# One core, two transformer-like blocks: all buffers placed anew in a partition, two of three state-space passes swapped

## The chip, the cores and the metric

One core of one Trainium2 chip. The time is device microseconds of one execution; before the change the median of three runs is 2079.72 us (2077.73 to 2080.58). Everything is float32 at the interface, batch 1, 256 tokens, model width 1024.

## What is computed

Two blocks in a row, each of depth 2. The first: an attention layer (differential attention in layer 0, dilated attention in layer 1), a cross attention to a memory `mem` of 256 tokens, and a gated network with a short convolution, each followed by a layer norm. The second: a bidirectional state-space layer on a context and on the tokens, then a convolution module, each followed by a gated network; scales and shifts come from conditioning vectors. Cut to what the change touches:

```python
x = layer_norm(ALPHA * x + diff_attention(x, ...))          # layer 1: dilated_attention
x = layer_norm(ALPHA * x + memory_cross_attention(x, mem, w_q, w_kv, w_o))
x = layer_norm(ALPHA * x + conv_glu(x, w_in, conv_w, conv_b, w_out))   # hidden width 2816
...
zxbcdt = h @ w_in                        # state-space mixer: context and tokens, 2 x 256 rows
y = rmsnorm(scan(...) * silu(z)); out = y @ w_out
h = h + g * swiglu(modulate(rmsnorm(h), shift, scale), ffn_w_in, ffn_w_out)
```

Nearly all of the arithmetic is the product of 256 rows of activations with a large weight matrix.

## The kernel before

**Split products.** A float32 matrix product is done as three fp32r products. A weight slab W is cut into a high half wh (rounded to fp32r) and a low half wl = W − wh, and so is the activation. TensorE adds wh·hi, wl·hi and wh·lo in one PSUM bank; below that is "a triple". A matmul has a stationary operand of 128x128, which a weight load (PEld) brings in, and a moving operand of 256 or 512 columns, which streams.

**Slabs.** Weights come from DRAM in slabs of 128 x 2048 floats (1 MB) into a ring of four slots (`ring`), issued in one fixed order on SP's queue. ACT writes the high half of each half slab into `w_hi` (L2807), POOL subtracts and writes the low half over the ring's own slot (`w_lo`, L2218). SP refills a slot when TensorE has begun a later slab (`slab_begun`); ACT waits for the DMA, POOL for ACT (`hi_ready`), TensorE for POOL (`lo_ready`). In the input slabs of the first block's network (stages f0 and f1) every second slab is a conditioning slab that TensorE reads unsplit (L1940), and POOL writes the network slab's low half into the neighbouring slot of `w_hi` instead.

**The products**, with the lines the prediction uses:
- `col_T_half` (L1710, L1712, L1714): weights stationary, activations stream, 256 columns. On `x_hi`, `x_lo` (queries, keys, networks) and on the memory's `m_hi`, `m_lo`. One slab is 16 triples.
- `col_N_split` (L1742, L1744, L1745): activations stationary, weights stream, 256 columns. On x and on m (values).
- `rows_split` (L1765): activations stationary, weights stream, 512 columns, two matmuls for each stationary operand, so a unit of six. On the networks' hidden layer (`h_hi`, `h_lo`) and, for attention outputs, on x.
- `half` (L1312, L1314, L1315): the state-space input, weights stationary in half slabs (`w_half` and `w_lo`), `s_hi`, `s_lo` stream, 512 columns (context and tokens) or 256 (tokens alone). Its order is wh·hi, wh·lo, wl·hi.
- L1534: the state-space output (`yT_hi`, `yT_lo` stationary, `w_swo` and `w_lo` stream, 512 columns).
Transposes, scores and the scan itself are plain f32 matmuls. All engines run programs written out by hand in one order, tied by semaphores; nothing plans at run time.

**Places.** A partition's bytes are taken in the order of the allocations; a large tile `arena` of 112 KiB is cut anew for each stage by `cut(at, ...)`, and the fp32r halves are further names for bytes in it (`part(name, offset, ...)`). Worked out from the sizes, in KiB from the first buffer:

| tile | before | after |
|---|---|---|
| ring = w_lo | 0 to 32 | 175.8 to 207.8 |
| w_hi | 175.8 to 207.8 | 143.8 to 175.8 |
| x_hi | 167.8 to 175.8 | 0 to 8 |
| x_lo | 62.5 to 70.5 | 8 to 16 |
| m_hi, m_lo | 119.8 to 135.8 | 40 to 56 |
| h_hi, h_lo | 95.8 to 139.8 | 16 to 60 |
| s_hi | 151.8 to 167.8 | 72 to 88 |
| s_lo | 40 to 56 | 127.8 to 143.8 |
| w_half (six of 4 KiB) | 143.8 to 151.8, 167.8 to 183.8 | 64 to 72, 0 to 8, 143.8 to 151.8 |
| yT_hi | 95.8 to 111.8 | 16 to 32 |
| yT_lo | 167.8 to 183.8 | 0 to 8, 143.8 to 151.8 |
| w_swo | 135.8 to 167.8 | 56 to 88 |
| x (residual) | 32 to 40 | 88 to 96 |

Of the kernel before, what the change touches and what calls it, by code (L numbers as in the profile page):

```python
# [30 lines left out]
P = 128  # L31
D = 1024
T = 256
NT = T // P
# [145 lines left out]
def build(nc, slabs, x_in, xT_in, memT_in, ctx_in, pt_in, row_in, ln_in, wdt_in, out):  # L180
    with ExitStack() as ctx:
# [25 lines left out]
        xT = xt2[:, :, T:2 * T]  # L207
        sideT = xt2[:, :, 0:T]
# [4 lines left out]
        tri_at = aligned()  # L213
        tri = sb("tri", [P, 4, NT, T])
# [7 lines left out]
        arena_at = aligned()  # L222
        arena = sb("arena", [P, 28672])

        def cut(at, *dims):
            n = int(np.prod(dims))
            assert at + n <= 28672, (at, dims)
            v = arena[:, at:at + n]
# [54 lines left out]
        gS = cut(18432, 6, 1024)  # L283
# [23 lines left out]
        m_hi = part("m_hi", arena_at + 4 * 6144, KC, T)  # L307
        m_lo = part("m_lo", arena_at + 4 * 8192, KC, T)
        h_hi = part("h_hi", arena_at, FC, T)
        h_lo = part("h_lo", arena_at + 4 * FC * T, FC, T)  # L310
# [26 lines left out]
        s_hi = part("s_hi", arena_at + 4 * 14336, 2, KC, T)  # L337
        s_lo = part("s_lo", xt2_at, KC, 2 * T)
        w_half = [part(f"w_half{at}", arena_at + 4 * at, KC, P)
                  for at in (12288, 13312, 18432, 19456, 20480, 21504)]  # L340
        yT_hi = part("yT_hi", arena_at, 16, T)
        yT_lo = part("yT_lo", arena_at + 4 * 18432, 16, T)
        w_swo = [part(f"w_swo{at}", arena_at + 4 * at, SLAB) for at in (10240, 12288, 14336, 16384)]
# [21 lines left out]
        acT = part("acT", arena_at + 4 * 28032, T)  # L365
# [3 lines left out]
        pair_sum = part("pair_sum", arena_at + 4 * 28480, 64)  # L369
# [135 lines left out]
        def more_vector(v, L, step, network, split_x, by_chunks, norm_stats, norm_scale):  # L505
# [348 lines left out]
            def split_y(g):  # L854

                v.wait_ge(S["y_hi"], L.took("y_hi"))
                snw = PT["snw"].start + 2 * g
                for c in range(2):
                    ins = v.scalar_tensor_tensor(
                        out=yT_lo[:, 2 * g + c, :], in0=ring_y[g % 2][:, c, :],  # L860
                        scalar=pt[:, snw + c:snw + c + 1], in1=yT_hi[:, 2 * g + c, :].bitcast(F32),
                        op0=ALU.mult, op1=ALU.subtract)
# [400 lines left out]
        def more_tensor(pe, L, free_of, frees, fill, slab, begun, col_T, col_T_split, col_N, rows,  # L1263
# [40 lines left out]
            def half(c, dst, hi_, lo_, new, waits=None):  # L1304

                if new:
                    pe.wait_ge(S["lo_ready"], L.took("lo_ready"))
                wh, wl = half_of(c), half_slab(w_lo, c)
                for k in range(KC):
                    if waits and k % 2 == 0:  # L1310
                        pe.wait_ge(S[waits], L.took(waits))
                    ins = pe.matmul(dst, wh[:, k, :], hi_(k), start=(k == 0), stop=False)  # L1312
                    begun(ins, k == 0 and c % 2 == 0 and waits != "c_split" and (c >= 4 or not new))
                    pe.matmul(dst, wh[:, k, :], lo_(k), start=False, stop=False)  # L1314
                    ins = pe.matmul(dst, wl[:, k, :], hi_(k), start=False, stop=(k == KC - 1))  # L1315
                return ins
# [206 lines left out]
            def swo_tile(j, tt, ks, hs, begins):  # L1523
# [5 lines left out]
                for k in ks:  # L1529
                    sh, sl = yT_hi[:, 2 * j + k, t], yT_lo[:, 2 * j + k, t]  # L1530
# [91 lines left out]
        def _(pe):  # L1622
# [467 lines left out]
            def weights_to_keys(k, hh):  # L2090
# [3 lines left out]
                for j in range(4):  # L2094
# [3 lines left out]
                    for tt in range(NT):  # L2098
                        ins = pe.transpose(bank[b][:, (j % 2) * T + tt * P:(j % 2) * T + (tt + 1) * P],
                                           gS[:, s, tt * 512 + j * P:tt * 512 + (j + 1) * P],  # L2100
# [231 lines left out]
        def _(v):  # L2332
# [349 lines left out]
            for q in range(DIL_HEADS // 2 + 1):  # L2682
                if q < DIL_HEADS // 2:
                    for hh in range(2):
                        slope = 2.0 ** (-8.0 * (2 * q + hh + 1) / DIL_HEADS)
                        i = 4 * (q % 2) + 2 * hh
                        for tt in range(NT):
# [3 lines left out]
                                out=gS[:, 2 * (q % 3) + hh, tt * 512:(tt + 1) * 512],  # L2691
# [7 lines left out]
                if q > 0:  # L2699
                    for hh in range(2):  # L2700
# [3 lines left out]
                        for tt in range(NT):  # L2704
                            part = gS[:, 2 * ((q - 1) % 3) + hh, tt * 512:(tt + 1) * 512]
# [19 lines left out]
        def _(a):  # L2725
# [272 lines left out]
            for q in range(pairs + 3):  # L2998
                for hh in range(2):
                    if q < pairs:  # L3000
# [3 lines left out]
                        for tt in range(NT):  # L3004
                            part = gS[:, 2 * (q % 3) + hh, tt * 512:(tt + 1) * 512]
# [108 lines left out]
```

## Time and profile before

| | |
|---|---|
| median of 3 runs | 2079.72 us (2077.73 to 2080.58) |
| profiled execution | span 2073.7 us from the first to the last instruction; its own time is not listed |
| PE, PEld | 1929.1 us busy (93%), 1704.5 us (82%), 13629 matmuls |
| DVE, ACT, POOL | 1045.7 us (50%), 999.0 us (48%), 1254.0 us (60%) |
| chain that ended last | PE 72%, DVE 14%, ACT 6%, POOL 4%, issue 2%, DMA 2% |
| DMA | 342.30 MB, 165 GB/s on average |

Times are microseconds unless marked ns. PE is TensorE's matmul, PEld its weight load, which the page shows beside the matmul before it; DVE, ACT and POOL are VectorE, ScalarE and GpSimd, SP issues DMAs. L1710 is line 1710 of the kernel. In a group's row stand line, engine, operation, out<-in tiles, shapes and count, then busy time, the mean ns of one, and the idle time before it with what ended it. Matmuls are pipelined: one's row begins before the row of the one ahead has ended, so durations add up to more than the time and the distance of starts is the rate. The granted clock is TensorE's, as a share of 2.4 GHz.

### The profile page before, as it was taken

Reading aid. Unit: us, or ns where it says so; the run is one execution under the profiler, and the core shown is the slowest. Engines: PE = TensorE matmul, PEld = TensorE weight load, DVE = VectorE, ACT = ScalarE, POOL = GpSimd, SP = SyncE. Lnnn points to the kernel's source line nnn. Section 1 sums busy time; section 2 is a strip of 40 time slices with the busy share of each in tenths; the row PEclk is TensorE's granted clock in tenths of the full one; section 3 lists DMA queues with packets and bytes.
Section 4 is the critical chain, followed back from the end, with each engine's and each line's share of the span. In section 5 each row is a group of like instructions: output and inputs, shape, how many; then the busy total and the mean of one; then the engine's idle time right before and its main releaser. Section 6 shows DMA issues by size and latency. Waiting matters only on the chain.

```text
span 2073.7 us, 34083 instructions
## 1 busy us (share of the span) xinstructions
PE 1929.1 (93%) x13629; PEld 1704.5 (82%) x13629; DVE 1045.7 (50%) x1524; ACT 999.0 (48%) x1726; POOL 1254.0 (60%) x583
## 2 busy tenths in 40 slices
PE   7999999998999989989999899898879999998997
PEld 7889788987999866868988788876669987958996
DVE  4473336633610173146666655688665533855631
ACT  4554344543444473435543444378745545525542
POOL 8767466687888504546788334200468886327895
PEclk9999999999999999999999899999989999989999
DMA  6335368764555404357763122221234554324552
GB/s 259 141 141 185 113 248 309 306 262 162 184 192 191 145 1 174 151 203 305 310 260 144 64 79 102 81 82 62 82 132 182 182 186 149 113 82 153 193 188 104
DMA packets 49217, 342.30 MB, mean 165 GB/s; under 512 B 5264, under 2 KB 7312, under 8 KB 8144
## 3 DMA queue, kind: packets, MB, share of 16 engines
q1 hardware_dynamic: 47440, 331.02, 43.5%
q0 software_dynamic: 1664, 9.70, 1.2%
q8 instruction: 80, 1.31, 0.3%
q14 instruction: 33, 0.27, 0.0%
HBM read 339.65 MB, written 1.05 MB: 164 GB/s over the span
## 4 chain that ended last, share of the span: by engine, by line
PE 72%; DVE 14%; ACT 6%; POOL 4%; issue 2%; DMA 2%; DVEq 0%; SPq 0%; ACTq 0%; POOLq 0%
PE bank L1710 13%; PE bank L1714 12%; PE bank L1712 12%; PE bank L1765 12%; POOL w_lo L2218 2%; PE bank L1940 2%; PE bank L1815 2%; PE bank L1312 2%; PE bank L1314 2%; PE bank L1315 2%; PE bank L1745 2%; PE bank L1744 2%; PE bank L1742 2%; ACT arena L1146 2%; DMA ring<-slabs_dram 2%
## 5 line engine op out<-in xcount | busy, mean ns | idle before, releaser
L2218 POOL TENSOR_TENSOR w_lo<-ring,w_hi 128x1024 fp32r<-128x1024 f32 x360 | 875.6, 2458 | 294.6 <-ACT w_hi L2807 294.3
L1710 PE MATMUL bank<-x_hi,w_hi 128*128 128x256 f32 x2176 | 616.6, 283 | 19.0 <-POOL w_lo L2218 14.7
L1714 PE MATMUL bank<-x_lo,w_hi 128*128 128x256 f32 x2176 | 618.0, 284 | 0.0
L2807 ACT ACTIVATE w_hi<-ring 128x1024 fp32r<-128x1024 f32 x448 | 448.8, 1052 | 334.3 <-DMA ring<-slabs_dram 326.9
L1710 PEld LDWEIGHTS bank<-x_hi,w_hi 128*128 128x128 f32 x2176 | 414.0, 190 | 38.8 <-issue 36.9
L1714 PEld LDWEIGHTS bank<-x_lo,w_hi 128*128 128x128 f32 x2176 | 413.1, 190 | 0.0
L1712 PE MATMUL bank<-x_hi,w_lo 128*128 128x256 f32 x1472 | 412.3, 280 | 0.0
L1712 PEld LDWEIGHTS bank<-x_hi,w_lo 128*128 128x128 f32 x1472 | 280.5, 191 | 0.0
L2218 POOL TENSOR_TENSOR w_hi<-ring,w_hi 128x1024 fp32r<-128x1024 f32 x88 | 208.9, 2397 | 105.0 <-ACT w_hi L2807 105.0
L2731 ACT ACTIVATE arena<-bank 128x512 f32<-128x512 f32 (+1 forms) x178 | 98.0, 563 | 284.4 <-PE bank L1714 191.3
L1712 PE MATMUL bank<-x_hi,w_hi 128*128 128x256 f32 x704 | 197.8, 281 | 0.0
L416 POOL TENSOR_TENSOR w_lo<-ring,w_half 128x1024 fp32r<-128x1024 f32 x32 | 77.1, 2417 | 112.3 <-ACT w_half L1033 112.2
L1712 PEld LDWEIGHTS bank<-x_hi,w_hi 128*128 128x128 f32 x704 | 133.5, 190 | 0.0
L729 DVE SCALAR_TENSOR_TENSOR arena<-bank,pt,arena 128x508 f32<-128x508 f32 (+3 forms) x128 | 87.2, 682 | 60.0 <-ACT arena L1048 56.4
L1765 PE MATMUL bank<-w_hi,h_hi 128*128 128x512 f32 x352 | 111.8, 394 | 3.8 <-POOL w_lo L2218 1.6
L1765 PE MATMUL bank<-w_lo,h_hi 128*128 128x512 f32 x352 | 111.3, 394 | 0.0
L1765 PE MATMUL bank<-w_hi,h_lo 128*128 128x512 f32 x352 | 111.0, 393 | 0.0
L2438 DVE TENSOR_TENSOR h_lo<-arena,h_hi 128x256 f32 (+1 forms) x44 | 90.5, 2057 | 33.3 <-ACT h_hi L2889 33.3
L1312 PE MATMUL bank<-s_hi,w_half 128*128 128x512 f32 (+1 forms) x288 | 104.6, 363 | 2.0 <-DVE s_lo L661 1.9
L2415 DVE TENSOR_TENSOR h_lo<-arena,h_hi 128x256 f32 (+1 forms) x44 | 101.5, 2308 | 5.0
L1314 PE MATMUL bank<-s_lo,w_half 128*128 128x512 f32 (+1 forms) x288 | 101.8, 353 | 0.0
L1315 PE MATMUL bank<-s_hi,w_lo 128*128 128x512 f32 (+1 forms) x288 | 101.8, 353 | 0.0
(350 smaller groups left out, 3538.5 us busy)
## 6 DMA issues: line engine op xcount, KB each, us to landing
ring<-slabs_dram SPq DMA_DIRECT2D x308, 1024.0 KB, 4.8
lnrow<-ln_dram POOLq DMA_DIRECT2D x6, 1024.0 KB, 5.4
arena<-slabs_dram SPq DMA_DIRECT2D x4, 1024.0 KB, 8.2
xt<-xT_dram SPq DMA_DIRECT2D x1, 1024.0 KB, 5.7
xt<-memT_dram SPq DMA_DIRECT2D x1, 1024.0 KB, 11.8
x<-x_dram SPq DMA_DIRECT2D x1, 1024.0 KB, 13.6
arena<-ctx_dram POOLq DMA_DIRECT2D x1, 1024.0 KB, 6.0
lnrow<-ln_dram POOLq DMA_DIRECT2D x2, 512.0 KB, 4.8
```

Of the source, the lines that this page charges most:

```text
L1312: ins = pe.matmul(dst, wh[:, k, :], hi_(k), start=(k == 0), stop=False)
L1314: pe.matmul(dst, wh[:, k, :], lo_(k), start=False, stop=False)
L1315: ins = pe.matmul(dst, wl[:, k, :], hi_(k), start=False, stop=(k == KC - 1))
L1710: ins = pe.matmul(dst, wh[:, k, c], src[0][:, k, :], start=(k == 0), stop=False)
L1712: ins = pe.matmul(dst, wl[:, k, c], src[0][:, k, :], start=False, stop=False)
L1714: ins = pe.matmul(dst, wh[:, k, c], src[1][:, k, :], start=False, stop=(k == KC - 1))
L1765: ins = pe.matmul(bank[2 * tt + h][:, :], st, w[:, k, h * 512:(h + 1) * 512], start=(first and n == 0), stop=(end and n == 2))
L2218: pool.tensor_tensor(dst[:, c], ring[:, s, c], w_hi[:, s, c].bitcast(F32), ALU.subtract).then_inc(S["lo_ready"], 1)
L2415: v.tensor_tensor(h_lo[:, j, :], act[:, u, :], h_hi[:, j, :].bitcast(F32), ALU.subtract).then_inc(S["hT_ready"], 1)
L2438: v.tensor_tensor(h_lo[:, j, :], act[:, u, :], h_hi[:, j, :].bitcast(F32), ALU.subtract).then_inc(S["hT_ready"], 1)
L2731: a.activation(dst, bank[b][:, :] if src is None else src, ACT.Copy if not kw else ACT.Identity, **kw).then_inc(free["act"][b], 1)
L2807: a.activation(w_hi[:, g % RING, c], ring[:, g % RING, c], ACT.Copy) \
```

## The change

`ring`, `x`, `xt2` and `tri` are allocated elsewhere; the arena is cut down to 72 KiB, and its last two parts (x_hi's 8 KiB, w_hi's 32 KiB) become tiles of their own, `xh_area` at the lower end and `wh_area` near the upper one. `cut` and the new `place` look up in which of the three pieces an offset lies. `gS` and `yT_lo`, which would straddle two pieces, become lists. In `half` the second and third matmul change places. No instruction is added or taken away.

```diff
-        ring_at = aligned()
-        ring = sb("ring", [P, RING, SLAB])
+        xh_at = aligned()
+        xh_area = sb("xh_area", [P, 2048])
+        tri_at = aligned()
+        tri = sb("tri", [P, 4, NT, T])
+        arena_at = aligned()
+        arena = sb("arena", [P, 18432])
         x = sb("x", [P, NT, D])
-        xt2_at = aligned()
-        xt2 = sb("xt2", [P, KC, 2 * T])
...
         xlat = sb("xlat", [P, KC, T])
-        arena_at = aligned()
-        arena = sb("arena", [P, 28672])
+        xt2_at = aligned()
+        xt2 = sb("xt2", [P, KC, 2 * T])
...
+        wh_at = aligned()
+        wh_area = sb("wh_area", [P, 8192])
+        ring_at = aligned()
+        ring = sb("ring", [P, RING, SLAB])
+
+        pieces = ((0, 18432, arena, arena_at), (18432, 20480, xh_area, xh_at),
+                  (20480, 28672, wh_area, wh_at))
...
+        def place(at, n):
+            (first, _, _, byte), = [p for p in pieces if p[0] <= at and at + n <= p[1]]
+            return byte + 4 * (at - first)
...
-        gS = cut(18432, 6, 1024)
+        gS = [cut(18432 + 1024 * i, 1024) for i in range(6)]
...
-        w_hi = part("w_hi", arena_at + 4 * 20480, RING, SLAB)
-        x_hi = part("x_hi", arena_at + 4 * 18432, KC, T)
+        w_hi = part("w_hi", place(20480, 8192), RING, SLAB)
+        x_hi = part("x_hi", place(18432, 2048), KC, T)
         x_lo = part("x_lo", tri_at, KC, T)
...
-        yT_lo = part("yT_lo", arena_at + 4 * 18432, 16, T)
+        yT_lo = [part(f"yT_lo{at}", place(at, 8 * T), 8, T) for at in (18432, 20480)]
...
                     ins = pe.matmul(dst, wh[:, k, :], hi_(k), start=(k == 0), stop=False)
                     begun(ins, k == 0 and c % 2 == 0 and waits != "c_split" and (c >= 4 or not new))
-                    pe.matmul(dst, wh[:, k, :], lo_(k), start=False, stop=False)
-                    ins = pe.matmul(dst, wl[:, k, :], hi_(k), start=False, stop=(k == KC - 1))
+                    pe.matmul(dst, wl[:, k, :], hi_(k), start=False, stop=False)
+                    ins = pe.matmul(dst, wh[:, k, :], lo_(k), start=False, stop=(k == KC - 1))
```

## Rows read from the trace of the kernel before

**Rows 1.** Chain of waits: shares of the span by line, the first lines
```profile
by line: PE bank L1710 12.6%; PE bank L1714 12.5%; PE bank L1712 12.2%; PE bank L1765 11.6%; POOL w_lo L2218 2.5%; PE bank L1940 2.1%; PE bank L1815 2.0%; issue 2.0%; PE bank L1312 2.0%; PE bank L1314 1.9%; PE bank L1315 1.9%; PE bank L1745
```

**Rows 2.** Cores: span and mean granted TensorE clock
```profile
core 0: 2073.7 us, clock 0.972
```

**Rows 3.** TensorE groups by shape: line, operation, tiles, count | busy us, mean ns | idle
```profile
L1712 PE MATMUL bank<-x_hi,w_lo 128*128 128x256 f32 x1472 | 412.3, 280 | 0.0
...
L1712 PE MATMUL bank<-x_hi,w_hi 128*128 128x256 f32 x704 | 197.8, 281 | 0.0
...
L1765 PE MATMUL bank<-w_hi,h_hi 128*128 128x512 f32 x352 | 111.8, 394 | 3.8 <-POOL w_lo L2218 1.6 <-issue 1.6 <-DVE arena L2435 0.6
...
L1742 PE MATMUL bank<-w_hi,x_hi 128*128 128x256 f32 x256 | 71.8, 280 | 0.0
...
L1312 PE MATMUL bank<-s_hi,w_half 128*128 128x512 f32 x160 | 66.2, 414 | 0.0
...
L1312 PE MATMUL bank<-s_hi,w_half 128*128 128x256 f32 x128 | 38.4, 300 | 2.0 <-DVE s_lo L661 1.9
...
L1712 PE MATMUL bank<-m_hi,w_lo 128*128 128x256 f32 x128 | 36.7, 286 | 0.0
...
L1744 PE MATMUL bank<-w_lo,m_hi 128*128 128x256 f32 x128 | 36.1, 282 | 0.0
...
L1765 PE MATMUL bank<-w_lo,x_hi 128*128 128x512 f32 x96 | 31.0, 394 | 0.0
```

**Rows 4.** Timeline of TensorE, L1710 on x: start us, duration us, what
```profile
1609.53 0.28 PE L1710 MATMUL bank<-x_hi,w_hi 128*128 128x256 f32 x1
...
1618.19 0.28 PE L1710 MATMUL bank<-x_hi,w_hi 128*128 128x256 f32 x1
```

**Rows 5.** Timeline, L1710 on m
```profile
257.34 0.28 PE L1710 MATMUL bank<-m_hi,w_hi 128*128 128x256 f32 x1
...
266.18 0.28 PE L1710 MATMUL bank<-m_hi,w_hi 128*128 128x256 f32 x1
```

**Rows 6.** Timeline, L1710 in the first block's network
```profile
929.10 0.28 PE L1710 MATMUL bank<-x_hi,w_hi 128*128 128x256 f32 x1
...
933.69 0.28 PE L1710 MATMUL bank<-x_hi,w_hi 128*128 128x256 f32 x1
```

**Rows 7.** Timeline, L1742 on x
```profile
558.92 0.28 PE L1742 MATMUL bank<-w_hi,x_hi 128*128 128x256 f32 x1
...
568.28 0.28 PE L1742 MATMUL bank<-w_hi,x_hi 128*128 128x256 f32 x1
```

**Rows 8.** Timeline, L1742 on m
```profile
163.74 0.28 PE L1742 MATMUL bank<-w_hi,m_hi 128*128 128x256 f32 x1
...
173.28 0.28 PE L1742 MATMUL bank<-w_hi,m_hi 128*128 128x256 f32 x1
```

**Rows 9.** Timeline, L1765 on h, rows of two matmuls
```profile
2010.59 0.62 PE L1765 MATMUL bank<-w_hi,h_hi 128*128 128x512 f32 x2
...
2024.46 0.62 PE L1765 MATMUL bank<-w_hi,h_hi 128*128 128x512 f32 x2
```

**Rows 10.** Timeline, L1312, 512 columns
```profile
1204.29 0.40 PE L1312 MATMUL bank<-s_hi,w_half 128*128 128x512 f32 x1
...
1208.49 0.40 PE L1312 MATMUL bank<-s_hi,w_half 128*128 128x512 f32 x1
```

**Rows 11.** Timeline, L1765 on x, rows of two matmuls
```profile
876.99 0.63 PE L1765 MATMUL bank<-w_hi,x_hi 128*128 128x512 f32 x2
...
888.24 0.63 PE L1765 MATMUL bank<-w_hi,x_hi 128*128 128x512 f32 x2
```

**Rows 12.** POOL groups by shape: the split at L2218 and the subtraction at L455
```profile
L2218 POOL TENSOR_TENSOR w_lo<-ring,w_hi 128x1024 fp32r<-128x1024 f32 x360 | 875.6, 2458 | 294.6 <-ACT w_hi L2807 294.3
...
L455 POOL TENSOR_TENSOR dist<-dist,xt 128x512 f32<-128x512 f32 x8 | 10.6, 1328 | 138.5 <-ACT xt L1110 138.5
```

More of the change, by code:

```diff
@@ L221, in build @@
         xlat = sb("xlat", [P, KC, T])
-        arena_at = aligned()
-        arena = sb("arena", [P, 28672])
+        xt2_at = aligned()
+        xt2 = sb("xt2", [P, KC, 2 * T])
+        xT = xt2[:, :, T:2 * T]
+        sideT = xt2[:, :, 0:T]
+        wh_at = aligned()
[4 more added lines that the diff above has]
+                  (20480, 28672, wh_area, wh_at))
         def cut(at, *dims):
             n = int(np.prod(dims))
-            assert at + n <= 28672, (at, dims)
-            v = arena[:, at:at + n]
+            (first, _, t, _), = [p for p in pieces if p[0] <= at and at + n <= p[1]]
+            v = t[:, at - first:at - first + n]
             if len(dims) == 2:
@@ L303, in build @@
         w_lo = part("w_lo", ring_at, RING, SLAB)
-        w_hi = part("w_hi", arena_at + 4 * 20480, RING, SLAB)
-        x_hi = part("x_hi", arena_at + 4 * 18432, KC, T)
+        w_hi = part("w_hi", place(20480, 8192), RING, SLAB)
+        x_hi = part("x_hi", place(18432, 2048), KC, T)
         x_lo = part("x_lo", tri_at, KC, T)
[L307 to L310, printed above, removed]
+        m_hi = part("m_hi", place(6144, 2048), KC, T)
+        m_lo = part("m_lo", place(8192, 2048), KC, T)
+        h_hi = part("h_hi", place(0, FC * T), FC, T)
+        h_lo = part("h_lo", place(FC * T, 5632), FC, T)
         diff_i = cut(15360, 512).bitcast(I32)
@@ L336, in build @@
         wdt2 = part("wdt2", dist_at, KC, P)
-        s_hi = part("s_hi", arena_at + 4 * 14336, 2, KC, T)
+        s_hi = part("s_hi", place(14336, 4096), 2, KC, T)
         s_lo = part("s_lo", xt2_at, KC, 2 * T)
-        w_half = [part(f"w_half{at}", arena_at + 4 * at, KC, P)
+        w_half = [part(f"w_half{at}", place(at, KC * P), KC, P)
                   for at in (12288, 13312, 18432, 19456, 20480, 21504)]
-        yT_hi = part("yT_hi", arena_at, 16, T)
-        yT_lo = part("yT_lo", arena_at + 4 * 18432, 16, T)
-        w_swo = [part(f"w_swo{at}", arena_at + 4 * at, SLAB) for at in (10240, 12288, 14336, 16384)]
+        yT_hi = part("yT_hi", place(0, 16 * T), 16, T)
+        yT_lo = [part(f"yT_lo{at}", place(at, 8 * T), 8, T) for at in (18432, 20480)]
+        w_swo = [part(f"w_swo{at}", place(at, SLAB), SLAB) for at in (10240, 12288, 14336, 16384)]
         def half_of(c):
@@ L364, in build @@
         nac = cut(27904, NT, 64)
-        acT = part("acT", arena_at + 4 * 28032, T)
+        acT = part("acT", place(28032, 256), T)
         expA = cut(28288, 64)
@@ L368, in build @@
         tmp = [cut(20480 + 256 * i, 4, 64) for i in range(6)]
-        pair_sum = part("pair_sum", arena_at + 4 * 28480, 64)
+        pair_sum = part("pair_sum", place(28480, 64), 64)
         sq4 = small[:, 206:210]
@@ L859, in split_y @@
                     ins = v.scalar_tensor_tensor(
-                        out=yT_lo[:, 2 * g + c, :], in0=ring_y[g % 2][:, c, :],
+                        out=yT_lo[g // 4][:, 2 * (g % 4) + c, :], in0=ring_y[g % 2][:, c, :],
                         scalar=pt[:, snw + c:snw + c + 1], in1=yT_hi[:, 2 * g + c, :].bitcast(F32),
@@ L1529, in swo_tile @@
                 for k in ks:
-                    sh, sl = yT_hi[:, 2 * j + k, t], yT_lo[:, 2 * j + k, t]
+                    sh, sl = yT_hi[:, 2 * j + k, t], yT_lo[j // 4][:, 2 * (j % 4) + k, t]
                     first, end = j == 0 and k == 0, j == 7 and k == 1
@@ L2690, in _ @@
                             v.tensor_tensor_reduce(
-                                out=gS[:, 2 * (q % 3) + hh, tt * 512:(tt + 1) * 512],
+                                out=gS[2 * (q % 3) + hh][:, tt * 512:(tt + 1) * 512],
                                 in0=bank[b][:, :], in1=dist[:, tt, :], scale=1.0, scalar=-3.0e38,
@@ L3004, in _ @@
                         for tt in range(NT):
-                            part = gS[:, 2 * (q % 3) + hh, tt * 512:(tt + 1) * 512]
+                            part = gS[2 * (q % 3) + hh][:, tt * 512:(tt + 1) * 512]
                             a.activation(part, part, ACT.Exp, bias=nmx[:, i + tt:i + tt + 1],
```

8 lines of the change are left out of this document (2 added, 6 removed).

## The prediction, written before the result was known

> **What bounds the kernel now.** I read the chain of waits first. By line, L1710, L1712 and L1714 hold 12.6 + 12.2 + 12.5 = 37.3% of it and L1765 11.6%; the splitting on POOL (L2218) holds 2.5% [rows 1]. So the end is set by TensorE streaming split weights. Next the granted clock: 0.972 on average [rows 2], so with levels of 1.2 and 2.4 GHz some 5.6% of the span runs at the lower one. The groups by shape give the counts [rows 3]; each count stands for one pass of three, so it is a count of triples (wh·hi, wl·hi, wh·lo). Their mean durations overlap and are no rate. The rate has to be read from start times in the timeline: from the first row to the last, divided by the triples between.
>
> That view shows what this change is about. The same shape, three matmuls of 256 columns at the full clock, does not always take the same time:
> - L1710 to L1714 on x: 25 triples in 1618.19 − 1609.53 = 8.66 us, 346.4 ns each [rows 4];
> - the same lines on the memory m: 25 in 8.84 us, 353.6 ns [rows 5];
> - the same lines in the first block's network, where the low half lies in another slot of w_hi: 13 in 4.59 us, 353.1 ns [rows 6];
> - L1742 to L1745 on x: 26 in 9.36 us, 360.0 ns [rows 7]; on m: 27 in 9.54 us, 353.3 ns [rows 8].
> Three levels, 6.7 ns apart. The code is the same within the first three and within the last two; what differs is where the operands lie.
>
> The page shows a weight load beside the matmul before it. So I pair, for every matmul, the operand that streams with the one that is loaded for the next matmul, and ask whether both lie on one side of a line somewhere between 70.5 KiB (end of x_lo) and 95.8 KiB (start of the arena):
> - x at L1710: x_hi with w_lo apart; x_hi with w_hi same; x_lo with w_hi apart: one pair.
> - m there: apart, same, same: two. The network: same, same, apart: two.
> - L1742 on x: w_hi with x_hi same; w_lo with x_lo same (both low); w_hi with x_hi same: three. On m: same, apart, same: two.
> One, two, two, three, two pairs against 346.4, 353.6, 353.1, 360.0, 353.3 ns: each pair on one side costs 6.7 ns (16 periods of 2.4 GHz), and none would leave 346.4 − 6.7 = 339.7 ns, which no row shows. Distance does not do it: w_hi and h_hi (58 to 112 KiB apart) must count as a pair below, w_lo and h_hi (64 to 118 KiB) must not.
>
> With 512 columns: L1765 on h has four pairs in its six matmuls and takes 13.87 us for ten sixes, 1387 ns [rows 9]; the state-space pass L1312 has three in three (s_hi with w_half twice, s_lo with w_lo) and takes 4.20 us for six triples, 700 ns, 1400 for six matmuls [rows 10]. Two pairs more, 13 ns more: the same step. None would be 1360 ns for six. One row does not fit: L1765 on x has four pairs too and takes 11.25 us for eight sixes, 1406 ns [rows 11], three steps too many. So the count is not the whole story for 512 columns.
>
> **The change part by part.** It adds and removes no instruction and no wait, and no DMA moves on any queue. It moves addresses, and swaps two of three matmuls in the state-space passes.
>
> Afterwards x_hi, x_lo, h_hi, h_lo, m_hi and m_lo lie in 0 to 60 KiB and w_hi, w_lo in 143.8 to 207.8 KiB, each on a side that the old places have shown. No pair is left in L1710, L1742 and L1765. Taken away, by the counts in [rows 3]:
> - L1710 on x: 1472 triples × 6.7 ns = 9.9 us.
> - the network: 704 × 13.4 = 9.4 us.
> - m, L1710 and L1742: (128 + 128) × 13.4 = 3.4 us.
> - L1742 on x: 256 × 20.2 = 5.2 us.
> - L1765 on h: 176 sixes × 27 = 4.8 us; on x: 48 sixes × (1406 − 1360) = 2.2 us, if all run at the rate shown.
> - State-space passes. New places: s_hi 72 to 88 KiB, s_lo 127.8 to 143.8, w_lo high, four of six w_half tiles at 0 to 8 and 64 to 72. In the old order (wh·hi, wh·lo, wl·hi) the placement alone would keep three pairs: s_hi with w_half, s_lo with w_lo, s_hi with w_half. In the new one (wh·hi, wl·hi, wh·lo) it is s_hi with w_lo apart, s_hi with w_half same, s_lo with w_half apart: one. If the line lies below s_hi, the first is the one pair instead. So 13.4 ns a triple, (160 + 128) × 13.4 = 3.9 us. All three passes wait for the same lo_ready before the first, so the swap adds no wait.
> - The state-space output (L1534): yT_lo is cut in two, w_swo goes low; I count four pairs before and after. Nothing.
> Sum 38.8 us. Plain f32 matmuls, transposes and POOL's, ACT's and DVE's work I cost at nothing, with the bounds below.
>
> At 1.2 GHz I count no saving, so 5.6% off: 36.6 us. Not all of that is on the path. The chain's 37.3% of 2073.7 us are 773 us for L1710 to L1714, while their triples take 1472 × 346.4 + 704 × 353.1 + 128 × 353.6 ns = 804 us even without the slower clock: at least 4% of them are followed by a wait for something else (a slab's split, a bank). I take 0.94: 34.4 us. What is late next in the long stages is POOL: two half slabs of 2458 ns [rows 12] make 4.92 us a slab against 16 × 346.4 = 5.54 us on TensorE before and 16 × 339.7 = 5.44 after. It still hides, with 0.5 us to spare.
>
> Bounds. Below: the step is a floor of its own, and 346.4 is as low as the chip goes. Then L1710 on x gains nothing and every other triple loses one step less. Above: with neither operand in the other's way a triple takes 3 × 256 columns at 2.4 GHz, 320 ns, and six of 512 take 1280. The rows themselves lie on a straight line through one, two and three pairs, so I take the point where it meets none, 339.7. For the engines, ring, w_hi and w_lo will all be on the upper side, where POOL reads ring from the lower one now. Its only row with both inputs on one side is the 512-column subtraction at L455, 1328 ns [rows 12]; twice that, 2656 ns, is the upper end for 1024 columns (the fixed part counted twice), 2458 the lower. Both are under 5.44 / 2 = 2720. I take 2458, the row of the operation itself.
>
> The Trainium skill, "TensorE: Matmul & The Clock Gate", section "Step-by-step: what each phase is for", says that TensorE reads SBUF through two independent ports and that loading the next weights takes nothing from the running matmul; "SBUF — State Buffer", section "Who interferes with whom", adds that PE never waits on anyone. By that rule the addresses are worth nothing and the time stays at 2080 us. The three levels in this trace disagree with it: 346.4 and 360.0 ns for one shape at one clock, 4% apart.
>
> The profiled execution has a span of 2073.7 us; its own time is not shown, and the median of the runs is 2079.7, so 6.0 us lie around the span or between executions. 2073.7 − 34.4 + 6.0 = 2045 us.
>
> **The rivals.**
> 1. *One step is the floor.* Sum without it: 8.1 fewer us for triples of two and three pairs ((704 + 256 + 256) × 6.7) and nothing from L1710 on x: 38.8 − 9.9 − 8.1 = 20.8, times 0.944 and 0.94 gives 18.5: 2061 us. For it: no row shows less than 346.4. Against it: equal steps so far.
> 2. *The side is not the cause,* and the levels follow from something that placement leaves alone, such as the order of the passes. For it: [rows 11] misfit. Against it: L1742 on x and on m is one code with two rates. No change: 2080 us.
> 3. *The whole loss goes.* 339.7 − 320 = 19.7 ns more for 1472 + 704 + 256 + 256 triples (53 us), 80 ns for 176 + 48 sixes (18 us), and nothing for state-space passes that keep a pair: 71 more us, times 0.944 and 0.94 gives 63: 1982 us. POOL's 4.92 would still pass under 5.12 us a slab. Against it: the straight line.
> 4. *The upper side gets crowded* (slower). POOL's split at L2218 then reads two tiles and writes one on the side where ACT writes w_hi, DMA lands and TensorE loads weights. It decides from 2.77 us a half slab, where POOL is as slow as TensorE is now (5.54 / 2). At 2.95 us, a fifth more than now, each of the 360 / 2 = 180 slabs of that form takes 5.90 instead of 5.54 us: 65 us more, against about 13 saved in the network and the state-space passes: 2131 us. Against it: the bound of 2656.
>
> **How the numbers follow.** Forecast 0.68 (its own range 2036 to 2055: factor on the path 0.8 to 1, and [rows 11] either way); one step as floor 0.10; no effect 0.09; all of the loss 0.05; crowding 0.08. The range 2025 to 2077 holds the first two cases and the near edge of the third, and leaves out the last two and most of the third, about 0.2. Within 0.2% (some 4 us, about what the measurement can tell): the third case, 0.08. Faster: 0.83. Slower: 0.09.
>
> **What would show it.** In the new trace: triples of 340 ns at L1710 on x, on m and in the network, and the same at L1742; sixes of about 1360 ns at L1765; 687 ns a triple at L1312; L2218 still near 2.46 us. If L1710 on x stays at 346, rival 1 holds; if L1742 on x stays at 360, rival 2; if L2218 passes 2.72 us and TensorE waits for w_lo, rival 4. I am wrong if rates fall and the time does not: then the path ran elsewhere.

## The result, and the profile after it

The kernel after takes 2060.68 us (median of 12 runs, 2054.74 to 2074.9) against 2077.63 us before (12 runs): the ratio is 0.9932, 95% interval 0.9916 to 0.9948, that is 11 to 17 us less. It is faster, by half of the 34.4 us forecast.

Chain of waits and cores of the kernel after, as in [rows 1, 2]. The lines named here are 14 higher than before, the tiles have kept their names:
```profile
by line: PE bank L1724 12.7%; PE bank L1726 12.2%; PE bank L1728 12.1%; PE bank L1779 9.8%; POOL w_lo L2232 4.2%; PE bank L1954 2.1%; PE bank L1829 2.0%; issue 2.0%; PE bank L1326 2.0%; PE bank L1328 2.0%; PE bank L1329 1.9%; PE bank L1756 
...
core 0: 2063.8 us, clock 0.969
```
The same lines hold the chain; L1779's share has gone from 11.6% to 9.8%, that of POOL's split from 2.5% to 4.2%. Rates come from starts again, last row minus first, divided by the units between.

Timeline of L1724 on x, as [rows 4], in two stretches:
```profile
1899.75 0.28 PE L1724 MATMUL bank<-x_hi,w_hi 128*128 128x256 f32 x1
...
1908.25 0.28 PE L1724 MATMUL bank<-x_hi,w_hi 128*128 128x256 f32 x1
...
1599.77 0.28 PE L1724 MATMUL bank<-x_hi,w_hi 128*128 128x256 f32 x1
...
1608.61 0.28 PE L1724 MATMUL bank<-x_hi,w_hi 128*128 128x256 f32 x1
```
25 triples in 8.50 us are 340.0 ns, the rate that no row of before showed. But 25 triples of the same line, with the same tiles, also take 8.84 us, 353.6 ns: more than the 346.4 of before. Each rate holds for a whole stretch of 1056 matmuls.

The network (L1724 in the first block), as [rows 6], two slabs one after the other:
```profile
318.71 0.28 PE L1724 MATMUL bank<-x_hi,w_hi 128*128 128x256 f32 x1
...
323.66 0.28 PE L1724 MATMUL bank<-x_hi,w_hi 128*128 128x256 f32 x1
...
326.26 0.28 PE L1724 MATMUL bank<-x_hi,w_hi 128*128 128x256 f32 x1
...
330.34 0.28 PE L1724 MATMUL bank<-x_hi,w_hi 128*128 128x256 f32 x1
```
14 triples in 4.95 us (353.6 ns), then 12 in 4.08 (340.0). The slabs alternate like this through nearly all of both networks.

On m (as [rows 5]), L1756 on x (as [rows 7]) and on m (as [rows 8]):
```profile
256.96 0.28 PE L1724 MATMUL bank<-m_hi,w_hi 128*128 128x256 f32 x1
...
265.46 0.28 PE L1724 MATMUL bank<-m_hi,w_hi 128*128 128x256 f32 x1
...
554.80 0.28 PE L1756 MATMUL bank<-w_hi,x_hi 128*128 128x256 f32 x1
...
563.30 0.28 PE L1756 MATMUL bank<-w_hi,x_hi 128*128 128x256 f32 x1
...
161.85 0.28 PE L1756 MATMUL bank<-w_hi,m_hi 128*128 128x256 f32 x1
...
170.69 0.28 PE L1756 MATMUL bank<-w_hi,m_hi 128*128 128x256 f32 x1
```
25 triples each: 340.0, 340.0 and 353.6 ns. The last had 353.3 before: nothing gained.

512 columns: L1779 on h (as [rows 9]), L1326 (as [rows 10]) and L1779 on x (as [rows 11]):
```profile
2009.43 0.62 PE L1779 MATMUL bank<-w_hi,h_hi 128*128 128x512 f32 x2
...
2023.16 0.62 PE L1779 MATMUL bank<-w_hi,h_hi 128*128 128x512 f32 x2
...
1208.39 0.39 PE L1326 MATMUL bank<-s_hi,w_half 128*128 128x512 f32 x1
...
1212.56 0.39 PE L1326 MATMUL bank<-s_hi,w_half 128*128 128x512 f32 x1
...
876.22 0.62 PE L1779 MATMUL bank<-w_hi,x_hi 128*128 128x512 f32 x2
...
887.21 0.62 PE L1779 MATMUL bank<-w_hi,x_hi 128*128 128x512 f32 x2
```
Ten sixes in 13.73 us are 1373 ns (forecast 1360), six triples in 4.17 us are 695 (forecast 687), eight sixes in 10.99 us are 1374 (forecast 1360).

POOL's splits, as [rows 12]:
```profile
L2232 POOL TENSOR_TENSOR w_lo<-ring,w_hi 128x1024 fp32r<-128x1024 f32 x360 | 876.7, 2462 | 287.7 <-ACT w_hi L2821 287.2
...
L469 POOL TENSOR_TENSOR dist<-dist,xt 128x512 f32<-128x512 f32 x8 | 10.6, 1331 | 138.5 <-ACT xt L1124 138.5
```
2462 ns against 2458: moving these tiles together cost POOL next to nothing.

Over the whole trace I sorted every triple at the full clock by its excess over 340 ns, in steps of 6.7. Before, L1710 on x had 1541 triples at one step, 381 at two, 117 at three; those at two and three are nearly all in the networks, where single triples take 349 to 357 ns and 353 is their mean. After, 1155 are at none and 878 at two.

Where the granted clock is 0.50, which is the lower of its two levels (1.2 GHz), the layouts make no difference. The first triples of a stretch of x_hi, here in a later run whose triples take 360 ns at the full clock (inputs_high, below):
```profile
1888.52 0.41 PE L1724 MATMUL bank<-x_hi,w_hi 128*128 128x256 f32 x1
...
1891.08 0.41 PE L1724 MATMUL bank<-x_hi,w_hi 128*128 128x256 f32 x1
```
Four triples in 2.56 us, 640 ns each, and 640 ns in the kernels before and after too. So the forecast was right to count no saving at the lower level.

### The profile page after: what moved, and what is told of

It reads as the page before. It is cut to its first block, busy times and chain, and to the rows that moved or that the text cites. A ratio compares the mean times of both kernels' runs of the same rounds, so it can differ in the third digit from the quotient of the medians.

```text
span 2063.8 us, 34083 instructions
## 1 busy us (share of the span) xinstructions
PE 1916.5 (93%) x13629; PEld 1696.5 (82%) x13629; DVE 1090.8 (53%) x1524; ACT 999.2 (48%) x1726; POOL 1255.1 (61%) x583
## 4 chain that ended last, share of the span: by engine, by line
PE 70%; DVE 14%; ACT 6%; POOL 6%; issue 2%; DMA 2%; DVEq 0%; SPq 0%; ACTq 0%; POOLq 0%
PE bank L1724 13%; PE bank L1726 12%; PE bank L1728 12%; PE bank L1779 10%; POOL w_lo L2232 4%; PE bank L1954 2%; PE bank L1829 2%; PE bank L1326 2%; PE bank L1328 2%; PE bank L1329 2%; PE bank L1756 2%; PE bank L1759 2%; PE bank L1758 2%; DMA ring<-slabs_dram 2%; ACT wh_area L1160 2%
## 5 line engine op out<-in xcount | busy, mean ns | idle before, releaser
L2232 POOL TENSOR_TENSOR w_lo<-ring,w_hi 128x1024 fp32r<-128x1024 f32 x360 | 876.7, 2462 | 287.7 <-ACT w_hi L2821 287.2
L1724 PE MATMUL bank<-x_hi,w_hi 128*128 128x256 f32 x2176 | 616.5, 283 | 18.1 <-POOL w_lo L2232 14.3
L1728 PE MATMUL bank<-x_lo,w_hi 128*128 128x256 f32 x2176 | 610.0, 280 | 0.0
L1724 PEld LDWEIGHTS bank<-x_hi,w_hi 128*128 128x128 f32 x2176 | 417.5, 192 | 38.2 <-issue 36.7
L2745 ACT ACTIVATE arena<-bank 128x512 f32<-128x512 f32 (+1 forms) x144 | 80.0, 559 | 274.5 <-PE bank L1728 191.0
L743 DVE SCALAR_TENSOR_TENSOR wh_area<-bank,pt,wh_area 128x508 f32<-128x508 f32 (+3 forms) x128 | 87.2, 682 | 60.0 <-ACT wh_area L1062 56.4
L1779 PE MATMUL bank<-w_hi,h_hi 128*128 128x512 f32 x352 | 111.3, 394 | 4.0 <-POOL w_lo L2232 1.9
L1779 PE MATMUL bank<-w_lo,h_hi 128*128 128x512 f32 x352 | 110.8, 392 | 0.0
L1779 PE MATMUL bank<-w_hi,h_lo 128*128 128x512 f32 x352 | 110.3, 391 | 0.0
L2452 DVE TENSOR_TENSOR h_lo<-arena,h_hi 128x256 f32 (+1 forms) x44 | 88.8, 2019 | 33.4 <-ACT h_hi L2903 33.4
L1326 PE MATMUL bank<-s_hi,w_half 128*128 128x512 f32 (+1 forms) x288 | 104.3, 362 | 1.9 <-DVE s_lo L675 1.9
L469 POOL TENSOR_TENSOR dist<-dist,xt 128x512 f32<-128x512 f32 x8 | 10.6, 1331 | 138.5 <-ACT xt L1124 138.5
```

The source lines that it names most:

```text
L743: ins = v.scalar_tensor_tensor(out=d3[:, :, lo:hi], in0=s3[:, :, lo + o:hi + o], scalar=pt[:, scw + k * 32 + j:scw + k * 32 + j + 1], in1= ...
L1724: ins = pe.matmul(dst, wh[:, k, c], src[0][:, k, :], start=(k == 0), stop=False)
L1728: ins = pe.matmul(dst, wh[:, k, c], src[1][:, k, :], start=False, stop=(k == KC - 1))
L1779: ins = pe.matmul(bank[2 * tt + h][:, :], st, w[:, k, h * 512:(h + 1) * 512], start=(first and n == 0), stop=(end and n == 2))
L2232: pool.tensor_tensor(dst[:, c], ring[:, s, c], w_hi[:, s, c].bitcast(F32), ALU.subtract).then_inc(S["lo_ready"], 1)
L2452: v.tensor_tensor(h_lo[:, j, :], act[:, u, :], h_hi[:, j, :].bitcast(F32), ALU.subtract).then_inc(S["hT_ready"], 1)
```

## The experiments

**The kernel after, run again (again_1, again_2).** No edit.

> The changed kernel once more, unchanged, for its trace. In its first trace every triple with no operand pair on one side runs at either 340.0 or 353.4 ns and keeps that rate to the end of its stretch. Theory A (the rate is caught by chance in timing when a stretch begins): stretches change their rate between executions, e.g. the 352 triples from 1543 us, all at 353.4 in the first trace, run at 340.0 in some other one, and in the first network the slabs at 340 and at 353 may change places. Theory B (fixed by the addresses of the slab, slot or bank that a stretch begins with): every stretch has the rate of the first trace. Time 2055 to 2075 us under A, 2060 to 2066 under B.

> As the run before: a third trace of the same kernel. A: a stretch's rate differs from at least one of the other two traces in more than a quarter of the long stretches. B: the same in all three.

2065.98 and 2067.38 us, one run each: both are in theory A's range and the first is in B's too, so the traces decide. The stretch at 1600 us (above: 353.6 ns) took 353.6 in the first and, in the second:
```profile
1600.00 0.28 PE L1724 MATMUL bank<-x_hi,w_hi 128*128 128x256 f32 x1
...
1608.50 0.28 PE L1724 MATMUL bank<-x_hi,w_hi 128*128 128x256 f32 x1
```
340.0 ns. Same program, same addresses: the state is set when a stretch starts, and held, and it differs between executions, as theory A has it. Of the nine stretches on x with 60 triples or more, four differ among the three executions; with a fourth execution of the same program (after_timed, below), all nine have shown both rates. It isn't drawn afresh for every slab, though: in the networks 340 and 353 alternate from slab to slab in all four executions, almost without exception. Triples on x at none and at two steps: 1155 and 878, 1100 and 928, 1295 and 734 in the three executions.

**The inputs on the weights' side (inputs_high).** x_hi and x_lo move to 127.8 to 143.8 KiB; the rest is the kernel after.
```diff
-        xh_at = aligned()
-        xh_area = sb("xh_area", [P, 2048])
-        tri_at = aligned()
-        tri = sb("tri", [P, 4, NT, T])
         arena_at = aligned()
...
         sideT = xt2[:, :, 0:T]
+        xh_at = aligned()
+        xh_area = sb("xh_area", [P, 2048])
+        tri_at = aligned()
+        tri = sb("tri", [P, 4, NT, T])
         wh_at = aligned()
```


> The changed kernel with x_hi and x_lo moved from the lower end (0 to 16 KiB) to 127.8 to 143.8 KiB, just below w_hi; all else on its side. Pairs on one side: three of three at L1724 on x, in the networks and at L1756 on x. Theory of pairs: these triples take 360 ns (340 + 3 x 6.7) instead of 340 or 353, those on m stay at 340 or 353; 2176 + 256 triples lose 7 to 20 ns each, so 15 to 45 us more than the changed kernel: about 2090 us, slower than before. Rival (placement is not the cause, rates are only caught by chance): triples at 340 or 353 as in the changed kernel, 2055 to 2070 us.

2094.77 us, ratio 1.0083 (1.0066 to 1.01): slower than before, as expected.
```profile
1929.76 0.28 PE L1724 MATMUL bank<-x_hi,w_hi 128*128 128x256 f32 x1
...
1938.76 0.28 PE L1724 MATMUL bank<-x_hi,w_hi 128*128 128x256 f32 x1
```
360.0 ns, and so in 1993 of 2043 sorted triples; the other 50, nearly all of them the first of a slab, took about 354. But L1779 on x, with every pair on one side, ran at 1360 to 1364 ns a six in all 37 sixes at the full clock, where pairs ask for 1400. That breaks the rule for 512 columns.

**The old layout with x_hi moved low, beside x_lo (ring_low).** The pieces of the arena and the order of the state-space passes are those of the kernel after. Against the kernel before, cut to the places that matter:
```diff
         ring = sb("ring", [P, RING, SLAB])
+        xh_at = aligned()
+        xh_area = sb("xh_area", [P, 2048])
+        tri_at = aligned()
+        tri = sb("tri", [P, 4, NT, T])
...
-        tri_at = aligned()
-        tri = sb("tri", [P, 4, NT, T])
```


> One part alone: the ring (w_lo) back at the lower end, 0 to 32 KiB, arena and w_hi at the upper one (103.8 to 207.8) as before the change, but x_hi beside x_lo at the lower end (32 to 48 KiB). Theory of pairs: one pair at L1724 on x (x_hi with w_lo), so 346.4 ns always, as before the change and without a second rate; one at L1756 on x, 346.4 instead of 360; none in the networks, so 340 or 353 as in the changed kernel; two on m, 353. Against the kernel before: 704 x 0 to 13 ns and 256 x 13.6 ns less, 3.5 to 13 us: 2065 to 2075 us. Rival (w_lo at the upper end is what matters): all rates as before the change, 2078 us.

2082.09 us, ratio 1.0027 (1.0018 to 1.0037): slower, a miss. The main product has one pair on one side, as before the change, and should run at 346. It ran at 353, and in the stretch of 1056 matmuls from 1877.6 us:
```profile
1929.94 0.29 PE L1724 MATMUL bank<-x_hi,w_hi 128*128 128x256 f32 x1
...
1939.10 0.29 PE L1724 MATMUL bank<-x_hi,w_hi 128*128 128x256 f32 x1
```
25 triples in 9.16 us, 366 ns. L1756 on x took 357 ns on average where one pair asks for 346. The networks came out as expected, at 340 or 353. The count of pairs does not set the rate.

**The state-space passes in their old order (old_order).**
```diff
-                    pe.matmul(dst, wl[:, k, :], hi_(k), start=False, stop=False)
-                    ins = pe.matmul(dst, wh[:, k, :], lo_(k), start=False, stop=(k == KC - 1))
+                    pe.matmul(dst, wh[:, k, :], lo_(k), start=False, stop=False)
+                    ins = pe.matmul(dst, wl[:, k, :], hi_(k), start=False, stop=(k == KC - 1))
```


> The changed kernel with the old order of the state-space passes (wh hi, wh lo, wl hi). Theory of pairs: three pairs on one side (s_hi with w_half, s_lo with w_lo, s_hi with w_half) as before the change, so 360 ns a triple of 256 and 1400 ns for six of 512 columns instead of 353 and 1387: about 3 us more in the whole, within the spread of single runs, 2060 to 2075 us. If the swap does nothing: 353 and 1387 ns as in the changed kernel.

2059.87 us in one run, inside the range of the kernel after. Triples of the passes took 354.1 ns on average with 256 columns and 694.6 with 512, against 353.8 and 694.9 in the kernel after: the swap does nothing that shows.

**All 16 side combinations by themselves (rates).** Stretches of 48 matmuls, each operand low or high, in steps of whole KiB:
```python
PLACES = {"xh": (0, 160), "xl": (8, 168), "wh": (16, 144), "wl": (24, 176)}
```


> None of the computation: the input is copied out, and TensorE alone runs stretches of 48 matmuls on constant tiles, each stretch after a gap of another length, so that it starts at another moment. Tiles wh, wl, xh, xl lie on the lower (0 to 32 KiB) or upper side (144 to 184 KiB), all 16 combinations, in the forms of the kernel: T as L1724 to L1728 (8 stretches for each), N as L1756 to L1759 (8), R as L1779 with 512 columns (4), O as T in the old order of the state-space passes (4); and S, as T with wh and wl on the upper side and one input tile at 48, 56, ... 128 KiB (4 each). Theory of pairs: a triple takes 340 ns plus 6.7 for each operand that streams on the same side as the weights loaded beside it; with none, 340 or 353.4 by the start, both seen among the 8 stretches. T with all on one side 360; T with wl low and the rest high 346.4 (the old main product), T with x and wl low and wh high (the product with the ring alone low, 353 or 367 there) is the open case: 346.4 by the count, 353 or 367 if the place of the pair in the triple matters. S changes from one kind of rate (340 or 353) to 360 at one place between 72 and 96 KiB. Rival (other engines' traffic on a side sets the rates, not TensorE's own two operands): with the other engines still, all combinations run alike.

Behind the very first stretch, every combination of sides took 360 ns in both forms of 256 columns, and 1360 to 1364 a six. Here the combination without a pair (weights low, inputs high):
```profile
1090.84 0.28 PE L85 MATMUL bank<-xh_H,wh_L 128*128 128x256 f32 x1
...
1094.44 0.28 PE L85 MATMUL bank<-xh_H,wh_L 128*128 128x256 f32 x1
```
Ten triples in 3.60 us. Sides do nothing, and there is no boundary between 48 and 128 KiB either. By itself this also fits the expectation's rival, that other engines' traffic makes the rates; the next kernel, as still as this one, decides that. The result looks like inputs_high throughout, 512 columns included. What both share: all operands have the same low address bits. Worked out from the allocations, the line that the prediction found between 70.5 and 95.8 KiB is two small tables, pt and row (78.5 to 83.8 KiB). They take 5440 bytes, 21 x 256 + 64: so every large tile allocated behind them stands 64 bytes further, modulo 256, than those ahead of them.

**Shifts of 32 and 64 bytes (shifts).** The same stretches; first both weights d bytes off the inputs, then each operand at 0 or 64:
```python
STEPS = [32 * i for i in range(17)]
SHIFTS = [(d, d, 0, 0) for d in STEPS]                       # wh wl xh xl
SHIFTS += [(a, b, c, d) for a in (0, 64) for b in (0, 64) for c in (0, 64) for d in (0, 64)]
```


> This kernel leaves the whole computation out. It runs stretches of 48 fp32r matmuls with all operands on the lower side: the 256-column triple with weights stationary (T), with activations stationary (N), and the 512-column six (R). First both weight operands are shifted by 0, 32, 64, ... 512 bytes against the inputs; then each of the four operands stands at a whole KiB or 64 bytes behind one, in all 16 combinations. In the kernel of 16 side combinations every triple took 360 ns and every six 1360 ns, and all its tiles lay at whole KiB from each other. In the four full kernels, pairs on one side were, worked out from the allocations, also pairs with the same byte address modulo 512 (128 or 448), and the kernel with its inputs moved high had all of them at 448. Theory L (what counts is the low part of the byte address of the operand that streams and of the one loaded beside it): at shift 0 and 512 the triples take 360 and sixes 1360 as before; at some shifts, 320 and 64 among the likely ones, triples take 340 or 353; the 16 combinations of 64 give 360 with all four alike, and less where fewer pairs are alike, 340 or 353 for weights at 64 and inputs at 0. Theory S (sides): nothing changes with the shift, since all lie on one side: 360 in all rows. Rival E (the other engines' traffic brings the fast states): 360 in all rows too; that rival is told from S by the two full kernels of this batch.

At shift 0, and twice at shift 64:
```profile
4081.03 0.28 PE L73 MATMUL bank<-xh,w 128*128 128x256 f32 x1
...
4084.63 0.28 PE L73 MATMUL bank<-xh,w 128*128 128x256 f32 x1
...
4129.28 0.28 PE L73 MATMUL bank<-xh,w 128*128 128x256 f32 x1
...
4132.68 0.28 PE L73 MATMUL bank<-xh,w 128*128 128x256 f32 x1
...
4781.90 0.28 PE L73 MATMUL bank<-xh,w 128*128 128x256 f32 x1
...
4785.43 0.28 PE L73 MATMUL bank<-xh,w 128*128 128x256 f32 x1
```
Ten triples in 3.60, 3.40 and 3.53 us: 360, 340 and 353 ns. No other engine moves data during a stretch, so neither the loss nor the two states need one. The rates return after 256 bytes (shift 256 and 512 as 0, 320 as 64). Between them (weights stationary, means from the second triple of a stretch to its last): 355 at 32, 352 to 360 at 96, 356 at 128, 360 at 160, 353 at 192 (340 once), 350 to 353 at 224. Sixes are fastest at 0 (1360 to 1364), then at 64 (1373), and 1394 to 1406 elsewhere: at shift 0, where 256 columns are among their slowest, 512 are at their fastest.

Not all of these operands lie on one side, as the expectation has it: the weights' tile of shift d begins at 33 KiB + 257 d bytes, so from 256 on it lies above 97 KiB, and the rates return all the same. The 16 combinations of 64 lie below 58 KiB.

With the offsets that the allocations of the full kernels give (modulo 256, w_hi, w_lo, input high, input low against a common zero), the stretches repeat the full kernels, but for one row:

| place | offsets | full kernel, ns | stretch alone, ns |
|---|---|---|---|
| before, L1710 on x | 64 0 64 0 | 346.4 [rows 4] | 347 |
| before, network | 64 64 64 0 | 353.1 [rows 6] | 353 to 354 |
| before, L1710 on m | 64 0 64 64 | 353.6 [rows 5] | 353 to 354 |
| before, L1742 on x | 64 0 64 0 | 352 and 368 in turn, mean 360.0 [rows 7] | 351 or 352 and 368 or 369 in turn, mean 360.0 |
| before, L1765 on h | 64 0 64 64 | 1387 [rows 9] | 1387 |
| before, L1765 on x | 64 0 64 0 | 1406 [rows 11]; two other stretches 1393 | 1393 |
| ring_low, L1724 | 64 0 0 0 | 353 or 366 | 353, once 366 |
| after, L1724 on x and m | 64 64 0 0 | 340 or 353 | 340 or 353 (12 to 4) |
| after, L1779 | 64 64 0 0 | 1373 | 1373 |

The row that is not repeated is [rows 11]: its 1406 holds in one of three stretches, and no stretch by itself showed it at these offsets.

**Full kernels that part side and address (same_phase, high_apart).** The first keeps the sides of the kernel after and makes the low address bits alike; the second keeps the sides of inputs_high and sets them apart again. Both only move the two tables: behind the ring in the first (shown), between `tri` and `wh_area` in the second.
```diff
-        pt = sb("pt", [P, NPT])
-        row = sb("row", [P, NROW])
...
         ring = sb("ring", [P, RING, SLAB])
+        pt = sb("pt", [P, NPT])
+        row = sb("row", [P, NROW])
```


> The kernel after with two small tables (pt and row, 5440 bytes) allocated behind the ring instead of ahead of it. Sides stay as in the kernel after: inputs at 0 to 60 KiB, weights at 138 to 203. But the weight slabs move down by 5440 bytes, so that x_hi, x_lo, m, h and w_hi, w_lo all have the same byte address modulo 512 (128). Theory S: as the kernel after, about 2061 us. Theory L: triples at 360 ns everywhere as in the kernel with inputs moved high, sixes of the networks' output at 1360; about 2095 to 2100 us, slower than before, since m and the network's hidden layer now meet the same address too.

> The kernel with its inputs moved high (2094.8 us, triples of 360 ns), with pt and row allocated between the inputs and w_hi: x_hi and x_lo stay on the upper side beside the weights (122.5 to 138.5 KiB), but their byte address modulo 512 becomes 128 again against 448 of the weights, as in the kernel after. Theory S: as that kernel, 2095 us, 360 ns. Theory L: triples back at 340 or 353 ns, about 2061 us as the kernel after.

same_phase: 2091.95 us, ratio 1.0076 (1.0056 to 1.0095). high_apart: 2060.72 us, 0.9921 (0.9902 to 0.9941). L1724 on x and L1779 on h in same_phase:
```profile
1929.87 0.28 PE L1724 MATMUL bank<-x_hi,w_hi 128*128 128x256 f32 x1
...
1938.87 0.28 PE L1724 MATMUL bank<-x_hi,w_hi 128*128 128x256 f32 x1
...
2025.12 0.61 PE L1779 MATMUL bank<-w_hi,h_hi 128*128 128x512 f32 x2
...
2038.72 0.61 PE L1779 MATMUL bank<-w_hi,h_hi 128*128 128x512 f32 x2
```
360.0 ns and 1360. And L1724 in high_apart:
```profile
1600.00 0.28 PE L1724 MATMUL bank<-x_hi,w_hi 128*128 128x256 f32 x1
...
1608.50 0.28 PE L1724 MATMUL bank<-x_hi,w_hi 128*128 128x256 f32 x1
```
340.0 ns (1044 triples in that run, 984 at 353). Two tables of 5 KiB together undo the whole gain or give it back; the sides don't matter.

**A search over offsets (search).** w_lo, x_hi and x_lo each at 0, 64, 128, 192 against w_hi: 64 combinations.

> This kernel leaves the whole computation out. Stretches of 48 fp32r matmuls as in the kernel of shifts: triples with weights stationary (T), with activations stationary (N), T with its second and third matmul swapped (O), and the 512-column six (R). w_hi's tile stands at a whole KiB; w_lo's, x_hi's and x_lo's each at 0, 64, 128 or 192 bytes behind one, in all 64 combinations; T and N five times, O twice, R once. Theory L, as the shifts left it (the byte address modulo 256 of what streams against that of what is loaded): the combination of the kernel before (w_lo, x_hi, x_lo at 192, 0, 192 against w_hi, which is 64, 0, 64, 0 turned by 192) gives 347, all alike 360, the kernel after's (0, 192, 192) 340 or 353. Open is whether any combination holds T at 340 in all five repeats, and N too. If w_lo may be chosen apart from w_hi, I expect few such, since a triple whose three matmuls meet three different offsets took 350 and more in the combinations of 64; a size for the best mean over T: 340 to 345. Theory S (sides): nothing changes, 360 everywhere.

One combination settled at 340 ns within four triples in all five repeats: w_lo 128 behind w_hi and both inputs 192 behind it, the offsets of the kernel after but for w_lo. With activations stationary it took 353 always, and a six took 1380.
```profile
5157.20 0.28 PE L72 MATMUL bank<-xh,wh 128*128 128x256 f32 x1
...
5159.24 0.28 PE L72 MATMUL bank<-xh,wh 128*128 128x256 f32 x1
```
Six triples in 2.04 us. The offsets of the kernel before, turned by a common 192 bytes, gave again what they gave in shifts: 347, 360 and 1393 ns in the three forms. So what counts is where the operands stand against each other.

**That offset in the full kernel (net_apart), beside the kernel after (after_timed).**
```diff
+        pt = sb("pt", [P, NPT])
         ring_at = aligned()
         ring = sb("ring", [P, RING, SLAB])
+        wh_at = aligned() + 128
+        wh_wide = sb("wh_wide", [P, 32 + 8192 + 32])
+        wh_area = wh_wide[:, 32:32 + 8192]
+        row = sb("row", [P, NROW])
...
+        net_at = {("f0", 1): (8192, -128), ("f0", 3): (16384, 24576 + 128),
+                  ("f1", 0): (24576, -128), ("f1", 2): (16384, 8192 - 128)}
```
`net_at` gives the bytes, from the start of w_hi, of a network slab's high and low half.

> The kernel after with the best offsets of the search: x_hi and x_lo 192 bytes (modulo 256) behind w_hi, as in after, but w_lo 128 behind it. For this pt is allocated ahead of the ring and the ring ahead of w_hi, row behind it; in the first block's networks the low half, which lies in a slot of w_hi, is moved by 128 bytes (into a strip of 128 bytes ahead of and behind w_hi, or into a neighbour's freed tail), except for the very last slab; the table small is closed up to pay for the strips. Theory L: triples with weights stationary on x and m at 340 ns in nearly all stretches (after: 878 to 1100 of 2030 at 353); L1742's successor on x at 353 always (after: 106 of 247), the networks' output at about 1380 a six instead of 1373. Sum against after: 878 to 1100 triples x 13.4 = 11.8 to 14.7 us less, 141 x 13.4 = 1.9 and 202 sixes x 7 = 1.4 more, times 0.944 and 0.94: 7.5 to 10 us less, 2051 to 2053 us. Rival C (in the full kernel other engines' traffic or the longer stretches let the 353 state return): half of the triples at 353 as in after, 2061 to 2064 us.

> The kernel after unchanged, timed beside the kernel with w_lo 128 bytes apart, so that the two are compared on one chip: about 2061 us by every theory, with 353 ns in 40 to 55% of the triples on x.

net_apart: 2058.34 us (five runs, 2053.7 to 2060.02), 0.9908 of before (0.9891 to 0.9926). after_timed: 2065.89 us (six, 2058.75 to 2066.7), 0.9935 (0.9917 to 0.9954). 7.5 us less by the medians, as the sum said, but 2058 where 2051 to 2053 was expected, since the kernel after itself was slower here than the 2061 assumed; the intervals overlap, so the times alone don't show the gain. The traces are clear: 1906 triples on x at 340 ns and 114 at 353, against 994 and 1037 in after_timed, so rival C does not hold. In f1 the low half of the very last slab had been left at its old offset. The slab before it, and that slab:
```profile
1039.01 0.28 PE L1734 MATMUL bank<-x_hi,net_hi_f 128*128 128x256 f32 x1
...
1043.09 0.28 PE L1734 MATMUL bank<-x_hi,net_hi_f 128*128 128x256 f32 x1
...
1045.34 0.28 PE L1734 MATMUL bank<-x_hi,net_hi_f 128*128 128x256 f32 x1
...
1049.93 0.28 PE L1734 MATMUL bank<-x_hi,net_hi_f 128*128 128x256 f32 x1
```
12 triples in 4.08 us (340.0), then 13 in 4.59 (353.1). L1766 on x took 353 ns always, as forecast. L1789 on h, forecast at 1380, took 1376 and 1384 in turn, 1380 on average.

## Why the forecast came out at half

**What held.** The rates, not the waits, set the time; the lowest rate that any run showed is 340 ns, as extrapolated, and not 346 or 320. That refutes rival 1 (one step is the floor: 2061 us, right by chance) and rival 3 (all of the loss goes). Rival 4 (crowding) is refuted by POOL's 2462 ns. The factors for clock and path served too. From the means over all triples and sixes at the full clock, those across a wait left out, the two traces give

- L1710 on x, main: 346.8 to 345.2 ns, 1472 times: 2.3 us (forecast 9.9);
- network: 353.7 to 347.2, 704: 4.6 (9.4);
- m: 353.5 to 342.0 in 128 at L1724, none at L1756: 1.5 (3.4);
- L1742 on x: 359.8 to 345.8, 256: 3.6 (5.2);
- L1765: 1386.8 to 1373.5 in 176 sixes, 1398.1 to 1373.4 in 48: 3.5 (7.0);
- state-space passes: 698.1 to 694.9 in 160 triples of 512 columns, 359.8 to 353.8 in 128 of 256: 1.3 (3.9).

Together 16.8 us; times 0.944 and 0.94, 14.9 us, inside the measured 11 to 17. The spans of the two traced executions are only 9.9 us apart (2073.7 and 2063.8), but at granted clocks of 0.972 and 0.969; span times clock, an estimate, is 16 us apart.

**The step that failed** is "No pair is left in L1710, L1742 and L1765", with 339.7 ns put in for all of them. Pairs on one side were not the cause. Rival 2 said so, and was wrong in what it put in their place and so in its consequence: something that the placement does change, the byte address modulo 256 of what streams against that of what is loaded, was the cause (same_phase, high_apart). In the kernel before the two could not be told apart, since the tables pt and row stood exactly on the line. And the new offset, 64, has two states of which the forecast knew one. The term for L1710 on x was mis-sized most: a steady 346.4 became a mix of 340 and 353.4 with a mean of 345.2.

**The misfit that was waved through.** [Rows 11] stood at 1406 with the same pair count as [rows 9] at 1387. Offsets explain part of it: x_lo and h_lo lay at different ones (1393 and 1387 alone). That row spoke against the pair rule. So did [rows 7], had its triples been read one by one:
```profile
558.92 0.28 PE L1742 MATMUL bank<-w_hi,x_hi 128*128 128x256 f32 x1
...
559.29 0.28 PE L1742 MATMUL bank<-w_hi,x_hi 128*128 128x256 f32 x1
...
559.64 0.28 PE L1742 MATMUL bank<-w_hi,x_hi 128*128 128x256 f32 x1
```
They take 0.37 and 0.35 us in turn (368 and 352 ns, unrounded) from one end of the stretch to the other. Every triple had the same three pairs, so the level of 360 that the rule was fitted to is a mean of two lengths, and the 353 of [rows 6] a mean of triples of 349 to 357.

The Trainium skill, "TensorE: Matmul & The Clock Gate", section "Step-by-step: what each phase is for", holds that loading the next weights takes nothing from the running matmul. The stretches of 340 to 366 ns for one code, with only addresses shifted and the other engines still, speak against it.

**What stays open.** What sets the state at a start, why it alternates from slab to slab in the networks, why w_lo at 128 leaves only the fast one, and what made the 1406 of [rows 11], was not settled. Nor is it shown how the addresses cost time: the runs show that they do, not by what.

## What to carry to other kernels

When one shape runs at several rates in one trace, list the operands' byte addresses and look at their low bits (here modulo 256) before their regions: a small odd-sized table between large buffers sets them. Measure the rates of the candidate offsets by themselves, in stretches short enough to start often, so that a second state shows. And a row that a rule doesn't fit is a reason for a wider range, not a footnote.

## What the runs showed that was not expected

- Triples of 256 columns: 360 ns with all operands at the same address modulo 256, 340 or 353 with the weights 64 bytes off the inputs, up to 366 at mixed offsets (single triples up to 369). Sixes of 512 columns the other way round: 1360 ns at the same address, up to 1406 apart. At the lower clock level none of this shows: 640 ns a triple in before, after, inputs_high, same_phase and net_apart alike.
- At one offset a stretch takes one of two rates (340 or 353.4 ns) from its first few triples to its end, 1056 matmuls long, and the next execution may have the other.
- Where two tables of 5440 bytes stand is worth 31 us in 2061 (same_phase against the kernel after) and 34 (inputs_high against high_apart), with no instruction changed.
